# Neighbourhood attention on key tiles of 4 grid rows by 32 columns, with the values re-ordered through DRAM

## The edit

A key tile of B is now 4 grid rows by 32 columns, still 128 tokens. Only 40 of the 64 columns of queries can see it (0 to 39 for the left half, 24 to 63 for the right), so a piece of a step is n rows of 40 queries instead of n rows of 64, taken with a stride from the queries and put with a stride into PSUM. A block takes 4 steps (5 before). The table of bias and mask has two sets of 18 entries of 40 columns (23 of 64 before). The keys are put in the new order as they are taken from PSUM. The values, whose tokens lie on partitions, go from PSUM to one of two staging buffers for each pass pair, from there to a DRAM scratch, and come back in the new order with two loads; both directions are issued on SyncE's queue, one and three places later in the list of jobs. The staging buffers lie in room of the gates' tiles and of A's mask, so the gates wait for the stores out of them.

```diff
-NE = 23
-NP = 12
+NE = 36
+NP = 18
+QW = 40
+Q0 = (0, 24)
...
-    def seg(b, t, u0, u1, x):
-        d0 = 2 * t - (8 * b + u0)
-        return (t, u0, u1 - u0 + 1, (6 - d0) if x else (17 - d0))
+    def inner(u0, n, d0):
+        return (u0, n, [(0, n, 7 - d0)])
 
     blocks = []
     for b in range(4):
         if b == 0:
-            segs = [seg(b, 0, 0, 5, 0), seg(b, 1, 0, 7, 0), seg(b, 2, 0, 7, 1), seg(b, 3, 0, 7, 1), seg(b, 4, 5, 7, 0),
-                    seg(b, 5, 7, 7, 0)]
-            packs = [[1], [2], [3], [0, 5], [4]]
+            rows = [[(0, inner(0, 8, 0)), (2, inner(5, 3, 3))], [(1, (0, 8, [(0, 4, 0), (4, 4, 7)]))]]
         elif b == 3:
-            segs = [seg(b, 10, 0, 1, 0), seg(b, 11, 0, 3, 0), seg(b, 12, 0, 7, 1), seg(b, 13, 0, 7, 1),
-                    seg(b, 14, 1, 7, 0), seg(b, 15, 3, 7, 0)]
-            packs = [[2], [3], [4], [5, 0], [1]]
+            rows = [[(6, (0, 8, [(0, 5, 7), (5, 3, 15)])), (5, inner(0, 4, -4))], [(7, inner(1, 7, 3))]]
         else:
-            segs = [seg(b, 4 * b - 2 + j, max(0, 2 * j - 7), min(7, 2 * j + 1), 0) for j in range(8)]
-            packs = [[3], [4, 7], [2, 0], [5, 6], [1]]
+            rows = [[(2 * b, inner(0, 8, 0)), (2 * b - 1, inner(0, 4, -4))],
+                    [(2 * b + 1, inner(1, 7, 3)), (2 * b + 2, inner(5, 3, 3))]]
         steps = []
-        for pk in packs:
-            off = 0
-            st = []
-            for i in pk:
-                t, u0, n, s0 = segs[i]
-                st.append((t, u0, n, s0, off))
-                off += 64 * n
-            steps.append(st)
+        for ch in range(2):
+            for pk in rows:
+                off = 0
+                st = []
+                for g, (u0, n, parts) in pk:
+                    st.append((g, ch, u0, n, off, parts))
+                    off += QW * n
+                steps.append(st)
         blocks.append(steps)
...
+    scr_v = nc.dram_tensor("scr_v", [2, 8, 256, 264], BF16).ap()
...
+    def grid(v):
+        return v.rearrange("p (r q) -> p r q", q=64)
+
+    def by_rows(v):
+        return v.rearrange("p (r q) -> p r q", q=QW)
+
+    vstage = [v.rearrange("p (a t n) -> p a t n", a=2, t=2) for v in (at(71680, 2112, BF16), mask_room[:, :])]
...
+                j["stage"] = kp % 2 if moved else None
+                if moved:
+                    j["use"] = 4 * slot + kp // 2
+                    P.v_ready[slot, kp] = (kp % 2, 32 * (j["use"] + 1))
+                    P.add("ev", j=j)
...
+                    P.later(1, lambda: P.add("vout", j=j))
+                    P.later(3, lambda: P.add("vback", j=j))
...
-                for (t, u0, n, s0, off) in j["st"]:
-                    q0 = 512 * j["b"] + 64 * u0
+                for (g, ch, u0, n, off, parts) in j["st"]:
+                    k0, r0 = 1024 * ch + 128 * g, 8 * j["b"] + u0
                     for h in range(2):
-                        m = e.matmul(bank(SB + h)[:, off:off + 64 * n],
-                                     lhsT=k_[h * 64:(h + 1) * 64, 128 * t:128 * t + 128],
-                                     rhs=q_[h * 64:(h + 1) * 64, q0:q0 + 64 * n], start=True, stop=True)
+                        m = e.matmul(by_rows(bank(SB + h)[:, off:off + QW * n]), lhsT=k_[h * 64:(h + 1) * 64, k0:k0 + 128],
+                                     rhs=grid(q_[h * 64:(h + 1) * 64, :])[:, r0:r0 + n, Q0[ch]:Q0[ch] + QW],
+                                     start=True, stop=True)
...
-                pe.wait_ge(s_aev, a["need_v"])
+                for i_, n_ in a["need_v"]:
+                    pe.wait_ge(s_vback[i_], n_)
+                pe.wait_ge(s_vset, 2)
                 pe.wait_ge(s_mask, j["mask"])
                 pe.wait_ge(s_ae, a["nd"][0])
                 pe.wait_ge(s_de, a["nd"][1])
                 st = j["st"]
-                for k_, (t, u0, n, s0, off) in enumerate(st):
+                for k_, (g, ch, u0, n, off, parts) in enumerate(st):
                     for h in range(2):
-                        m = e.matmul(bank((NB, DB)[h])[:, 64 * u0:64 * (u0 + n)], lhsT=v_cols(vAs[a["hf"]], t, jj, h),
-                                     rhs=ps[j["ip"]][:, h, off:off + 64 * n], start=(a["si"] == 0 and k_ == 0),
+                        m = e.matmul(grid(bank((NB, DB)[h]))[:, u0:u0 + n, Q0[ch]:Q0[ch] + QW],
+                                     lhsT=v_cols(vAs[a["hf"]], 2 * g + ch, jj, h),
+                                     rhs=by_rows(ps[j["ip"]][:, h, off:off + QW * n]), start=(a["si"] == 0 and k_ == 0),
                                      stop=(a["last"] and k_ == len(st) - 1), skip_group_check=True)
...
+                    if j["stage"] is not None:
+                        act.wait_ge(s_vset, 3 + j["slot"])
+                        act.wait_ge(s_vout[j["stage"]], 16 * j["use"])
+                        dst = vstage[j["slot"]][:, j["stage"]]
+                    e.activation(out=v_heads(dst),
...
+                    if j["grid"]:
+                        dst = dst.rearrange("p (x r q) -> p x r q", x=2, q=32)[:, :, 8 * tb:8 * tb + 8, :]
+                        o = o.rearrange("p (r x q) -> p x r q", x=2, q=32)
...
+                    for s_ in s_vout:
+                        act.wait_ge(s_, 64)
...
+                    for (r0, nr, s0) in parts:
+                        pv_ = ps[j["ip"]][:, :, off + QW * r0:off + QW * (r0 + nr)].rearrange("p h (w q) -> p h w q", q=QW)
+                        m = e.tensor_tensor(out=pv_, in0=pv_, in1=ebr[pair % 2][:, :, NP * ch + s0:NP * ch + s0 + nr, :],
+                                            op=ALU.mult)
...
+            elif kind == "vout":
+                j = a["j"]
+                sp.wait_ge(s_aev, j["aev"])
+                e.dma_start(out=scr_v[j["slot"], j["kp"]].rearrange("(t p) n -> p t n", t=2),
+                            in_=vstage[j["slot"]][:, j["stage"]]).then_inc(s_vout[j["stage"]], 16)
+            elif kind == "vback":
+                j = a["j"]
+                sp.wait_ge(s_vout[j["stage"]], 16 * (j["use"] + 1))
+                sp.wait_ge(s_pv, j["vfree"])
+                sp.wait_ge(s_vback[j["stage"]], 32 * j["use"])
+                tokens = scr_v[j["slot"], j["kp"]].rearrange("(r x q) n -> x r q n", x=2, q=32)
+                for ch in range(2):
+                    e.dma_start(out=vAs[j["slot"]][:, 2 * j["kp"] + ch, :], in_=tokens[ch]).then_inc(s_vback[j["stage"]], 16)
```

More of the change, by code:

```diff
@@ L230, in build @@
     mbias = din("mbias", [128, 24])
-    rpbg = din("rpbg", [128, 8, NE * 64])
+    rpbg = din("rpbg", [128, 8, NE * QW])
     c_ident = din("c_ident", [128, 128], BF16)
@@ L260, in build @@
     ps = [pt[:, i, :].rearrange("p (h x) -> p h x", h=2) for i in range(NPB)]
-    maskA = sb("maskA", [128, 2, 512], BF16)
+    mask_room = sb("mask_room", [128, 1056], BF16)
+    maskA = mask_room[:, 0:1024].rearrange("p (a n) -> p a n", a=2)
     kmT = sb("kmT", [128, 4, 256], BF16)
@@ L273, in v_cols, with v_heads @@
         return v[:, kt, 132 * jj + 2 * h:132 * jj + 2 * h + 128]
-    def v_heads(v, kp):
-        return v[:, 2 * kp:2 * kp + 2, :].rearrange("p t (h n) -> p (t h) n", n=66)[:, :, 0:64]
+    def v_heads(v):
+        return v.rearrange("p t (h n) -> p (t h) n", n=66)[:, :, 0:64]
+    def grid(v):
[3 more added lines that the diff above has]
+    vstage = [v.rearrange("p (a t n) -> p a t n", a=2, t=2) for v in (at(71680, 2112, BF16), mask_room[:, :])]
     def bank(i):
@@ L290, in build @@
     rt = [at(53760 + 2048 * k, 2048, F32) for k in range(2)]
-    ebr = [at(o, 5888, BF16).rearrange("p (h w q) -> p h w q", h=2, w=NE) for o in (37376, 49408)]
+    ebr = [at(o, 5760, BF16).rearrange("p (h w q) -> p h w q", h=2, w=NE) for o in (37376, 49408)]
     rps = [at(o, 3072, F32) for o in (43264, 46336)]
@@ L326, in build @@
     s_set = sem("consts_set")
+    s_vout, s_vback = ([sem(k + str(i)) for i in range(2)] for k in ("v_out", "v_back"))
     s_bp = sem("b_ratio")
@@ L408, in build, with v_half @@
     subs = [(hf, g, jj) for hf in range(2) for g in AORD[hf] for jj in range(2)]
-    def v_half(wname, slot, kp, u, tok, tiles, last, st):
+    def v_half(wname, slot, kp, u, tok, tiles, last, st, moved=False):
         def f():
@@ L421, in f @@
                 j["vfree"] = P.v_free.get((slot, kp), 0)
-                P.v_ready[slot, kp] = j["aev"]
-                P.add("ev", j=j)
+                j["stage"] = kp % 2 if moved else None
[5 more added lines that the diff above has]
+                    P.later(3, lambda: P.add("vback", j=j))
+                else:
+                    P.v_ready[slot, kp] = j["aev"]
+                    P.add("ev", j=j)
                 if last:
@@ L446, in vB_group @@
         st = {}
-        l = [v_half("B%dv" % hf, hf, kp, u, (128 * (2 * kp + u), 1), (0, 16), kp == 7, st) for u in range(2)]
+        l = [v_half("B%dv" % hf, hf, kp, u, (128 * (2 * kp + u), 1), (0, 16), kp == 7, st, True) for u in range(2)]
         return lambda: (l[0](), l[1]())
@@ L459, in f @@
             slot = w % (3 - which)
```

(53 more changed lines are left out.)

## The program it belongs to

```python
kr = min(NA_ROWS_MAX, rows)                                    # 8
r_start = jnp.clip(r_ids - kr // 2, 0, rows - kr)
c_start = jnp.clip(c_ids - NA_COLS // 2, 0, GRID_W - NA_COLS)
col_mask = (c_ids[None, :] >= c_start[:, None]) & (c_ids[None, :] < c_start[:, None] + NA_COLS)
bias = rpb[:, dr + NA_ROWS_MAX - 1][..., dc + NA_COLS - 1]
sc = jnp.einsum('bhrqd,bhrjkd->bhrqjk', q5, k_rows) * (hd ** -0.5)
sc = jnp.where(col_mask[:, None, :], sc + bias[None], NEG)
p = jax.nn.softmax(sc, axis=(-2, -1))
out = jnp.einsum('bhrqjk,bhrjkd->bhrqd', p, v_rows)
```

## Where the time went without the edit

| | before |
|---|---|
| time, median of 3 runs | 990.56 us (987.87 to 1058.59) |
| the profiled execution | 983.4 us |
| its span, slowest core | 982.4 us |
| TensorE products, busy | 930.6 us (95%) |
| VectorE, busy | 426.0 us (43%) |
| ScalarE, busy | 486.6 us (50%) |
| GpSimd, busy | 215.9 us (22%) |
| chain that ended last, TensorE's share | 78% |

### One profiled run, no edit

One profiled execution on the slowest core, in us unless ns is written; L12 is line 12 of the kernel. 1 busy time (PEld: TensorE's weight loads), 2 busy tenths in 40 slices (PEclk: granted clock), 3 DMA queues, 4 the chain that ended last, 5 costly groups with the idle time before them and its releaser, 6 DMA issues.

```text
span 982.4 us, 16611 instructions; the slowest of 8 cores (962.4 to 982.4 us)
## 1 busy us (share of the span) xinstructions
PE 930.6 (95%) x5520; PEld 483.5 (49%) x5520; DVE 426.0 (43%) x638; ACT 486.6 (50%) x736; POOL 215.9 (22%) x206
## 2 busy tenths in 40 slices
PE   2897999999999999999999799998999999999996
PEld 2554656655666665544445244443444444444443
DVE  3523235556443654453443355553322222222476
ACT  4745674445665445666666476663222222222343
POOL 0100000000220000222232244442833343433200
PEclk9998999999999999999999899999999999999999
DMA  8964523424524154642336533346370070200395
GB/s 237 265 111 114 114 55 55 75 46 94 119 38 86 39 97 104 152 93 61 81 53 112 98 50 56 54 43 102 96 132 17 1 126 4 41 3 1 103 319 199
DMA packets 46802, 89.54 MB, mean 91 GB/s; under 512 B 16256, under 2 KB 25472, under 8 KB 46080
## 3 DMA queue, kind: packets, MB, share of 16 engines
q1 hardware_dynamic: 38368, 58.07, 23.2%
q0 software_dynamic: 8352, 30.41, 19.6%
HBM read 100.71 MB, written 8.55 MB: 111 GB/s over the span
## 4 chain that ended last, share of the span: by engine, by line
PE 78%; DMA 11%; SPq 3%; ACT 2%; DVE 2%; issue 2%; POOL 0%; DVEq 0%; ACTq 0%; POOLq 0%
PE psall L1013 29%; PE psall L1103 15%; PE psall L991 9%; PE psall L1114 8%; PE psall L1128 6%; DMA scr_f<-cB 4%; PE psall L1037 3%; DMA cB<-arena 2%; PE psall L1061 2%; PE psall L1026 2%; DMA arena<-arena 2%; PE psall L1048 2%; DMA accn<-x 1%; ACT za L1156 1%; DVE accn L1342 1%
## 5 line engine op out<-in xcount | busy, mean ns | idle before, releaser
L1013 PE MATMUL psall<-hT,ring 128*128 128x512 bf16 x1568 | 372.2, 385 | 0.8 <-DVE hT L1303 0.8
L1013 PEld LDWEIGHTS psall<-hT,ring 128*128 128x128 bf16 x1568 | 143.5, 99 | 180.4 <-issue 30.7
L1217 ACT ACTIVATE pt<-psall 128x1024 bf16<-128x1024 f32 (+3 forms) x176 | 167.6, 952 | 23.8 <-PE psall L1026 12.0
L1103 PE MATMUL psall<-hT,ring 128*128 128x512 bf16 x736 | 173.9, 379 | 0.0
L1245 ACT ACTIVATE arena<-psall,mb_sb 128x512 f32<-128x512 f32 x92 | 63.3, 688 | 176.9 <-PE psall L1103 174.9
L1384 DVE SCALAR_TENSOR_TENSOR arena<-arena,psall 128x512 f32<-128x512 f32 x96 | 65.8, 687 | 178.1 <-PE psall L1114 157.8
L1186 ACT ACTIVATE arena<-psall 128x512 bf16<-128x512 f32 x128 | 76.5, 598 | 107.5 <-PE psall L1013 107.2
L991 PE MATMUL psall<-ring,hT 128*128 128x256 bf16 x1024 | 123.6, 276 | 5.9 <-DVE hT L1303 5.5
L991 PEld LDWEIGHTS psall<-ring,hT 128*128 128x128 bf16 x1024 | 104.9, 115 | 20.8 <-issue 11.0
L1103 PEld LDWEIGHTS psall<-hT,ring 128*128 128x128 bf16 x736 | 72.0, 98 | 86.9
L1333 DVE TENSOR_TENSOR pt<-pt,maskA 128x896 bf16<-128x896 bf16 (+1 forms) x80 | 54.8, 686 | 103.4 <-ACT pt L1217 103.3
(11 more groups left out here) (94 smaller groups left out, 806.9 us busy)
## 6 DMA issues: line engine op xcount, KB each, us to landing
ring<-w_in POOLq DMA_DIRECT2D x44, 512.0 KB, 7.2
out<-hT SPq DMA_DIRECT2D x16, 512.0 KB, 4.4
arena<-arena SPq DMA_DIRECT2D x96, 64.0 KB, 2.6
accn<-x SPq DMA_DIRECT2D x8, 512.0 KB, 13.1
accd<-x SPq DMA_DIRECT2D x8, 512.0 KB, 14.6
arena<-scr_f SPq DMA_DIRECT2D x32, 128.0 KB, 3.0
arena<-scr_f SPq DMA_DIRECT2D x16, 256.0 KB, 5.4
hT<-x SPq DMA_DIRECT2D x7, 512.0 KB, 5.7
```

Of the source, the lines that this page charges most:

```text
L1013: m = e.matmul(o, lhsT=wv[:, c, col:col + 128], rhs=hT[:, c, j["tb"] * 512:(j["tb"] + 1) * 512], start=(c == 0), stop=(c == 7))
L1103: m = e.matmul(bank(b0), lhsT=wv[:, c, a["nc4"] % 2 * 128:a["nc4"] % 2 * 128 + 128], rhs=hT[:, c, sl], start=(c == 0), stop=(c == 7))
L1217: e.activation(out=ps[j["ip"]][:, :, lo:hi], in_=sv[:, :, lo:hi], func=AF.Exp, scale=sc_c if kind == "scoreC" else 0.125).then_inc(s_exp, 1)
```

## Measured

Slower: a run takes 1.9% more time than it did.

The changed kernel takes 1007.67 us where the kernel before takes 990.67: ratio 1.0194, 95% interval 1.0138 to 1.025, so it is slower by 17 us. Taken again on another chip it is 994.9 against 977.75, ratio 1.0206 (1.009 to 1.0322).

The account below looks back on a forecast made before the run. The prediction took TensorE to bound the kernel from 408 to 682 us. From 990.6 us it took off 12.5 for fewer columns and added 2 for ScalarE's waits, giving 980 us, range 969 to 990.

Parts of the forecast that it names:

- TensorE sets the pace, and fewer columns shorten it.: Branch B, 408 to 682 us: TensorE bounds; 19,200 fewer columns each for score and value products save 12.5 us.
- land well before their first use: Value trips through DRAM on SyncE's queue: they arrive before needed; only ScalarE sometimes waits, for two staging buffers.
- 2.6 us a landing: Value trips on SyncE's queue: each DMA was taken to need about 2.6 us from issue to landing.
- 2 us lost to ScalarE waiting for staging buffers: Last two windows of the dilated part, eight groups in a row: ScalarE waits now and then for stores, 2 us lost.
- The strongest way to the other side, 999 us,: All eight groups hold ScalarE for one landing, 8 x 2.6 = 21 us; TensorE runs dry behind it; 999 us.
- The 980 us: Whole kernel: the predicted time, 1.1% less than before; chance of a time within 2% was 0.83.

## Afterwards

### Why the prediction was wrong

Main cause of the measured outcome: the value trips sit in SyncE's in-order queue, among the round trips that fetch, store and read back the softmax denominators of every block of 512 queries. Averaged over eight cores and eight blocks, SyncE's own time for a block, its issues and its waits for landings, rises from 10.1 to 17.1 us, while TensorE's block takes 14.6. The time that SyncE waits for other engines, its slack, falls from 5.4 to 0.5 us a block. The denominators come late, VectorE, GpSimd and ScalarE stand for them in order, and TensorE runs dry: of the four passes of branch B, the third takes 81.1 us instead of 69.2 and the second 65.0 instead of 62.4 (medians of the cores). In the second comparison, on another chip, where the changed kernel took 1.0206 of before, the third took 79.8, and the second, at 60.2, lost nothing.

It is shown by undoing parts of it. With the trips left out, the new tiles took 0.9951 of before; with the two loads of each trip issued three places later, the same bytes, 1.0022; and with the trips untouched but two other waits of the same queue merged into one, 0.9929. The first two were measured on yet another chip, and before took 978.2 us there and 977.75 on the chip of the 1.0206.

- **TensorE sets the pace, and fewer columns shorten it.** Right in the passes in which TensorE stays busy, and the term was a little small. 12.5 us over four passes were forecast, 3.1 a pass; the first pass gave 3.8 us on the median core, and so did the second with the trips left out or with their loads alone issued later.
- **The step that failed: the trips "land well before their first use", and their only price is ScalarE waiting for a staging buffer.** The first half held: on no core did TensorE wait for a value load. The second did not. The price was looked for at the engine that writes the staging buffers and not at the engine that issues the DMAs. Each group adds to SyncE's block a store, the wait for its landing and two loads, in front of a store that TensorE depends on. That came to 7.0 us a block, where the kernel before had 5.4 us of slack in SyncE's 16.4.
- **2.6 us a landing.** Too small: that is the row of a 64 KB copy. The values' store of 132 KB took 3.3 us (median, slowest core) in the last windows of branch A and 5.3 in branch B.
- **2 us lost to ScalarE waiting for staging buffers.** That wait exists (7.2 us on the median core), but the term was less than half of what showed: in three runs with the trips branch B begins at 412.7 to 414.2 us, and at 409.0 without them on the same chip, some 4 to 5 us later. That all of this is that wait was not shown.
- **The strongest way to the other side, 999 us,** had the right sign, half the size and the wrong engine: ScalarE held up in the last windows of A. That part is the 4 to 5 us above; the rest came two passes later. That its 999 us lie near the time measured is luck.
- **The 980 us were not there even without the trips,** whose saving would have been 1.3%: the kernel without them gained 0.5%. Its third pass stayed at 70.1 us (69.2 before), and fell to 65.8 only when SyncE's two waits for the denominators' stores were merged. In the kernel before that pass took 63.1 us on two cores and up to 71.4 on the others. So in that pass the queue, and not TensorE alone, set the time already, and fewer columns there bought nothing.

Still open is the share of each link. With the wait for the values kept and the loads moved behind it the kernel took 1.0036 of before, with the wait gone and the loads at their place in the list 0.9977, and the changed kernel, with both, 1.0206. Each alone is nearly free. In the first SyncE's own time is 15.3 us a block, close to the 16.1 of the changed kernel in the second comparison, so the sum of SyncE's waits does not by itself give the loss. The order may matter too: in the changed kernel the landing of the values, the loads and the denominators' store follow one another. How the loss divides was not measured.

### What to carry to other kernels

Treat the engine that issues DMAs as an engine with a busy time: add up, for one block, its issues and its waits for landings, and compare that with the block of the engine that sets the pace before putting one more store-wait-load on its queue. Look at how much of that block the issuing engine waits for others: when this slack is gone, the queue sets the pace. Wait late: with the loads placed so far behind their store that it had landed, the trips added 0.5 us to SyncE's block here (11.0 against 10.5 without them) and not 5.6 (16.1), and two landings waited for together cost 2.7 us in the block looked at, where they had cost 4.1 and 4.7. A queue that is too slow by a few us a block shows its loss later than the blocks that cause it, here in the pass after those into which the trips were put.

### What was not expected of the hardware

- A 4 KB store issued right behind two value loads of 66 KB and a bias load of 360 KB on the same queue landed in 4.6 us (median of eight cores, passes 1 and 2); in the kernel before, with the bias load alone and some 2 us ahead of it, in 1.7. Not all of the step is the loads': with the new tiles and no trips it landed in 2.6.
- Products with strided operands, 40 of every 64 columns read from SBUF and 40 of every 64 written to PSUM, took what contiguous ones of their width take. In the first pass, at a granted clock of 1.00, a value product of 320 columns took 4.3 / 20 = 215 ns, against 2.6 / 12 = 217 for a contiguous one in the kernel before at the same clock, and a score product 3.1 / 20 = 155 against 1.9 / 12 = 158.
